# Attention phase, VectorE: the memory cell's denominators and division move behind the next step's minima, its statistics one step later and ahead of the output

## The chip, the cores and the metric

The kernel runs on one core of a Trainium2 chip. A core has five engines with instruction streams of their own, which wait for each other through semaphores alone: TensorE (PE) multiplies matrices, VectorE (DVE), ScalarE (ACT) and GpSimd (POOL) compute on tiles in SBUF, the first two of them also on PSUM, and SyncE (SP) issues DMAs. The metric is device time in microseconds from launch to end; less is better.

## The reference, cut to what matters

One decoder layer with three token mixers. The one that the change touches is an mLSTM, a matrix memory, which each of four heads reads like this (for a query row t, in chunks):

```
num = inter[..., None] * einsum('bthd,bhde->bthe', q, c) + einsum('btsh,bshe->bthe', wq, v)
den = inter * einsum('bthd,bhd->bth', q, n) + sum(wq, axis=2)
h = num / maximum(abs(den), exp(-m_t))[..., None]
...
h = o_gate * h
mu = mean(h, axis=-1, keepdims=True)
var = mean(square(h - mu), axis=-1, keepdims=True)
return (h - mu) * rsqrt(var + LN_EPS) * norm_w
```

The other two mixers are softmax attentions with three sets of scores, called sel, win and fox below. All the mixers' outputs are then merged, projected, normalised and sent through 16 experts.

## The kernel before, in words

The program is a row of phases with barriers between them: projections, attention, the merge of the branches, the routing and the experts. The change is in `attention`.

Its work is 48 units: three kinds (sel, win, fox), eight tiles of 128 queries each in a list order (`tiles`), two pairs of heads. A loop over steps v = -2 to 48 runs on every engine, and each engine writes its own part of each step down in a fixed order. In step v PE computes the scores of unit v+2, turns the exponentials of unit v (transposes in groups of four, through three PSUM banks), multiplies the values of unit v-1, turns the rest of unit v and as the last of its transposes the unit's `ratio`, and then does one task of the memory (`misc`). DVE in step v takes the reciprocal of the sums of unit v (`attn_inv`), the minima of unit v+2 (`maxima`: it adds the bias to the scores and keeps the least, tile `attn_least`), copies group 1 of the turned unit v out of PSUM (`copies`), multiplies the output of unit v-1 (`outputs`), and does DVE's part of the task. ACT copies the other groups, takes the exponentials of unit v+2 once their minima are there, and copies out what `ml_t` has turned. POOL spreads the reciprocals into the ratios of unit v, gates and normalises the memory's output, and adds finished outputs up.

The memory has three tasks for each tile t of 128 rows: `ml_s` (products of keys and queries, which DVE multiplies by the decays into `attn_w`), `ml_o` (the value products, which DVE puts together in `attn_num`) and `ml_t` (PE turns the finished `attn_y`, ACT copies it out). `ml_o` of t = 0 to 7 stands in steps 4, 6, 9, 12, 15, 18, 21 and 24, `ml_t` in steps 7, 10, 13, 16, 19, 22, 25 and 26. Between them lie, on DVE, the denominators (L1867 to L1869) and the division (L1872, `attn_y`); on POOL the gate, in the step after `ml_o` (`gate_output`, L1939); on DVE the statistics (L1889, L1894, L1896 `attn_ve`); on POOL the normalisation, two steps after `ml_o` (`normalise`: the power L1944, then L1946 and L1948), after the ratios of that step and ahead of the addition (L1958). `ml_t` waits for the normalised y (`y_ready`).

The semaphores that matter here: PE may not overwrite a PSUM slot of scores or of a task until the minima or the task's readers are done with it (`slot_free`), and the turn of a ratio waits for POOL (`ratio_done`).

Of the kernel before, what the change touches and what calls it, by code (L numbers as in the profile page):

```python
# [24 lines left out]
PT = SEQ // P  # L25
# [202 lines left out]
class Side:  # L228
# [6 lines left out]
    def upto(self, u):  # L235
        while self.next is not None and SIDE_FROM + STEP_AT[self.next] <= u:
            self.next = next(self.program, None)
# [1279 lines left out]
def attention(k, z, zg, tb, a, br):  # L1517
# [94 lines left out]
    with st, nc.Block() as block:  # L1612
# [157 lines left out]
        def _(dve):  # L1770
            nchain = [0]

            def chain(ins):

                nchain[0] += 1
                ins.then_inc(s["chain"], 1)
                dve.wait_ge(s["chain"], nchain[0])
# [26 lines left out]
            def copies(u):  # L1804
                for g in range(ngroups[u]):
                    if by_vector(g):
                        dve.wait_ge(s["turned"], groups_upto(u) + g + 1)
                        if u >= 2:
                            dve.wait_ge(s["pv_mm"], u - 1)
                            dve.wait_ge(s["out_done"], u - 1)  # L1810
                        t = turns_of(u, g)
                        nc.vector.tensor_copy(b["probs_t"][:, u % 2, t[0]:t[-1] + 1, :].rearrange("p n q -> p (n q)"), k.ps[bank_of[u, g]][:, 0:len(t) * P]).then_inc(s["dve_copied"], 1)
# [15 lines left out]
            def bc(t):  # L1828
                return t.unsqueeze(2).to_broadcast([P, H, HD])

            def misc(n):
                kind, t = tasks[n]
                X, Y = XY(n)
                if kind not in by_dve:
                    return
                dve.wait_ge(s["misc_mm"], n + 1)
                if kind == "cmp_s":
                    cs = b["cmp_s"]
                    dve.wait_ge(rs["table_loaded"], 16)
                    for e in range(2):  # L1840
                        nc.vector.tensor_tensor(cs[:, :, e:H:2, :], (X, Y)[e][:, :].rearrange("p (i x j) -> p i x j", i=PT, x=2),
                                                k.c("cmp_bias").rearrange("p (i h j) -> p i h j", i=PT, h=H)[:, :, e:H:2, :], ALU.add).then_inc(s["misc_dve"], 1)
                    dve.wait_ge(s["misc_dve"], upto(by_dve, n + 1))
                    chain(nc.vector.tensor_reduce(b["cmp_max"][:, :, :], cs[:, :, :, :], AX.X, ALU.max))
                    chain(nc.vector.tensor_scalar(b["cmp_max"][:, :, :], b["cmp_max"][:, :, :], FLOOR, None, ALU.max))
                    flat = cs[:, :, :, :].rearrange("p i h j -> p (i h) j")
                    nc.vector.tensor_tensor(flat, flat, b["cmp_max"][:, :, :].rearrange("p i h -> p (i h)").unsqueeze(2).to_broadcast([P, PT * H, 32]), ALU.subtract).then_inc(s["cmp_shift"], 1)
                elif kind == "ml_s":
                    dve.wait_ge(s["e_masked"], t + 1)
                    for e in range(2):  # L1850
                        nc.vector.tensor_tensor(b["w"][:, t % 2, e:H:2, :], (X, Y)[e][:, 0:2 * P].rearrange("p (x q) -> p x q", x=2), decay(t)[:, e:H:2, :], ALU.mult).then_inc(s["misc_dve"], 1)
                else:
                    num = b["num"][:, t % 2]
                    intra = X[:, 0:H * VW1].rearrange("p (h d) -> p h d", h=H)
                    if t == 0:
                        nc.vector.tensor_copy(num[:, :, :], intra).then_inc(s["misc_dve"], 1)
                    else:
                        for e in range(2):
                            c0 = (4 * VW1, 0)[e]
                            nc.vector.tensor_tensor(num[:, e:H:2, :], (X, Y)[e][:, c0:c0 + 2 * VW1].rearrange("p (x d) -> p x d", x=2),  # L1860
                                                    a["inter"][:, t, e:H:2].unsqueeze(2).to_broadcast([P, 2, VW1]), ALU.mult).then_inc(s["inter_done"], 1)
                        dve.wait_ge(s["inter_done"], 2 * t)
                        nc.vector.tensor_tensor(num[:, :, :], num[:, :, :], intra, ALU.add).then_inc(s["misc_dve"], 1)
                    dve.wait_ge(s["misc_dve"], upto(by_dve, n + 1))
                    den, den2 = b["den"][:, t % 2, 0, :], b["den"][:, t % 2, 1, :]
                    d = num[:, :, HD]
                    chain(nc.vector.scalar_tensor_tensor(den, d, -1.0, d, ALU.mult, ALU.max))  # L1867
                    chain(nc.vector.tensor_tensor(den, den, a["exp_neg_m"][:, t, :], ALU.max))
                    chain(nc.vector.reciprocal(den2, den))  # L1869
                    if t >= 4:  # L1870
                        dve.wait_ge(s["misc_mm"], tasks.index(("ml_t", t - 4)) + 1)
                    nc.vector.tensor_tensor(b["y"][:, t % 4], num[:, :, 0:HD], bc(den2), ALU.mult).then_inc(s["y_done"], 1)  # L1872

            def cmp_normalise():
                cs = b["cmp_s"]
# [8 lines left out]
            def statistics(t):  # L1884

                y = b["y"][:, t % 4]
                dve.wait_ge(s["og_done"], t + 1)
                for h in range(H):
                    nc.vector.bn_stats(b["stats"][:, h, :], y[:, h, :]).then_inc(s["st_done"], 1)  # L1889
                dve.wait_ge(s["st_done"], 2 * H * t + H)  # L1890
                if t >= 2:
                    dve.wait_ge(s["y_ready"], t - 1)
                for h in range(H):
                    nc.vector.bn_aggr(b["mv"][:, t % 2, h, :], b["stats"][:, h, :]).then_inc(s["st_done"], 1)  # L1894
                dve.wait_ge(s["st_done"], 2 * H * (t + 1))
                nc.vector.tensor_scalar(b["ve"][:, t % 2, :], b["mv"][:, t % 2, :, 1], EPS, None, ALU.add).then_inc(s["ve_done"], 1)  # L1896

            stats_at = {step_of["ml_o", t] + 1: t for t in range(PT)}
            for v in steps:
                if 0 <= v < NU:  # L1900
                    dve.wait_ge(s["exped"], 2 * (v + 1))
                    nc.vector.reciprocal(b["inv"][:, v, :], b["sums"][:, v, :]).then_inc(s["inverted"], 1)
                if v + 2 < NU:
                    maxima(v + 2)
                if 0 <= v < NU:
                    copies(v)
                if v >= 1:
                    outputs(v - 1)
                if v == step_of["cmp_s", 0] + 1:
                    cmp_normalise()  # L1910
                if v in stats_at:
                    statistics(stats_at[v])
                if v in task_at:
                    misc(task_at[v])

# [1078 lines left out]
```

## Time and profile before

| what | value |
|---|---|
| time, median of 3 runs | 1499.23 us (1496.45 to 1501.51) |
| the profiled execution's own time | 1497.76 us |
| its span, from the first to the last instruction | 1496.1 us |
| PE matmul busy | 1363.6 us, 91% |
| PE weight loads busy | 1184.2 us, 79% |
| DVE busy | 612.0 us, 41% |
| ACT busy | 515.8 us, 34% |
| POOL busy | 367.6 us, 25% |

All the numbers below come from the profiled execution. The shares are averages over phases with different limits; in the attention phase the engines hand work to each other in every step, so how much an instruction matters is read from who waits for whom there. The granted clock is the share of full speed that TensorE's clock had in a stretch.

### The profile page before, as it was taken

The page shows a single profiled execution, that of the slowest core. Times are in us where ns is not written, and L with a number is a line of the kernel's source. Part 1 is how long each engine was busy: PE and PEld are TensorE (multiplying, and loading weights), DVE is VectorE, ACT ScalarE, POOL GpSimd, SP SyncE. Part 2 cuts the span into 40 slices and gives each one's busy share as a digit, 9 for nine tenths or more (in the row PEclk, how much of TensorE's full clock was granted, in tenths as well). Part 3 has the DMA queues.
Part 4 walks back from the last instruction along what each step waited for, and adds up shares of the span by engine and source line. Part 5 has one row for each costly group of instructions (what it writes and reads, how often), then busy time and mean ns, then how long its engine had stood idle before and what let it go on. Part 6 is the DMA issues. An engine that isn't in the chain of part 4 may idle for free. (4 is left out here: it accounts for less than half of the span.)

```text
span 1496.1 us, 23663 instructions
## 1 busy us (share of the span) xinstructions
PE 1363.6 (91%) x8917; PEld 1184.2 (79%) x8917; DVE 612.0 (41%) x1593; ACT 515.8 (34%) x962; POOL 367.6 (25%) x463
## 2 busy tenths in 40 slices
PE   4999999999999999978988978979985999999965
PEld 3999999999898989965665658968875888888832
DVE  6222212222423224035676657863553333333327
ACT  5421221132121231126555655540002333433336
POOL 5211150020202000001443213631133322322217
PEclk9999999999999999979999998989995999999988
DMA  7254394163624222954004018762107887788965
GB/s 212 64 165 148 113 251 124 53 171 82 184 72 143 64 68 79 187 179 91 1 2 159 19 42 258 228 231 81 68 29 198 234 290 256 256 277 277 324 232 193
DMA packets 188962, 228.29 MB, mean 153 GB/s; under 512 B 47606, under 2 KB 157302, under 8 KB 187486
## 3 DMA queue, kind: packets, MB, share of 16 engines
q1 hardware_dynamic: 176270, 186.25, 41.4%
q0 software_dynamic: 12592, 40.71, 8.7%
q8 instruction: 63, 1.03, 0.3%
q14 instruction: 37, 0.30, 0.1%
HBM read 167.89 MB, written 60.19 MB: 152 GB/s over the span
## 5 line engine op out<-in xcount | busy, mean ns | idle before, releaser
L1255 PE MATMUL psum<-proj_x_hi,proj_w_hi 128*128 128x362 f32 (+1 forms) x1056 | 358.5, 339 | 1.7 <-POOL proj_x_lo L1461 1.2
L1255 PE MATMUL psum<-proj_x_lo,proj_w_hi 128*128 128x362 f32 (+1 forms) x1056 | 348.4, 330 | 0.0
L1255 PE MATMUL psum<-proj_x_hi,proj_w_lo 128*128 128x362 f32 (+1 forms) x1056 | 348.2, 330 | 0.0
L1255 PEld LDWEIGHTS psum<-proj_x_hi,proj_w_hi 128*128 128x128 f32 x1056 | 200.8, 190 | 8.7 <-POOL proj_x_lo L1461 2.5
L1255 PEld LDWEIGHTS psum<-proj_x_lo,proj_w_hi 128*128 128x128 f32 x1056 | 200.8, 190 | 0.0
L1255 PEld LDWEIGHTS psum<-proj_x_hi,proj_w_lo 128*128 128x128 f32 x1056 | 200.5, 190 | 0.0
L1380 DVE TENSOR_TENSOR proj_w_lo<-proj_w_raw,proj_w_hi 128x1024 fp32r<-128x1024 f32 x44 | 54.5, 1238 | 273.8 <-ACT proj_w_hi L1288 273.7
L1317 ACT ACTIVATE proj_sig<-psum,proj_bias 128x362 f32<-128x362 f32 (+1 forms) x72 | 40.4, 564 | 247.9 <-PE psum L1255 231.4
L2809 PEld LDWEIGHTS psum<-moe_xgt,expert_gate_w 128*128 128x128 f32 x512 | 83.2, 190 | 13.1 <-issue 13.1
L2809 PE MATMUL psum<-moe_xgt,expert_gate_w 128*128 128x192 f32 x512 | 90.1, 329 | 0.7 <-ACT moe_xgt L2854 0.7
L2809 PE MATMUL psum<-moe_xgt,expert_up_w 128*128 128x192 f32 x512 | 88.4, 326 | 0.0
L2809 PEld LDWEIGHTS psum<-moe_xgt,expert_up_w 128*128 128x128 f32 x512 | 84.1, 190 | 0.0
L1335 ACT ACTIVATE proj_feat<-psum,proj_bias 128x362 f32<-128x362 f32 (+1 forms) x51 | 28.6, 565 | 156.2 <-PE psum L1255 153.6
L2005 ACT ACTIVATE attn_scores<-attn_scores,attn_least 128x640 f32<-128x640 f32 (+7 forms) x96 | 71.1, 745 | 23.2 <-DVE attn_least L1800 23.1
L2764 POOL DMA_INDIRECT expert_rows<-moe_y_out,moe_idx_to x32 | 47.3, 1478 | 110.0 <-ACT moe_y_out L2872 105.1
L1999 ACT COPY attn_probs_t<-psum 128x512 f32<-128x512 f32 (+2 forms) x94 | 46.4, 512 | 73.2 <-PE psum L1697 73.0
L1697 PEld LDWEIGHTS psum<-const,attn_scores 128*128 128x128 f32 x408 | 45.5, 146 | 31.4 <-issue 19.1
L1697 PE MATMUL psum<-const,attn_scores 128*128 128x128 f32 x408 | 64.1, 292 | 3.2 <-ACT attn_probs_t L1999 3.1
L2901 DVE TENSOR_TENSOR moe_wd_lo<-expert_down_w,moe_wd_hi 128x2048 fp32r<-128x2048 f32 x16 | 36.7, 2292 | 70.5 <-ACT moe_wd_hi L2859 70.5
L2117 PE MATMUL psum<-merge_br_hi,merge_branch_w_hi 128*128 128x364 f32 (+1 forms) x144 | 50.7, 352 | 15.1 <-DVE merge_br_lo L2160 12.9
L2205 POOL TENSOR_TENSOR merge_whole<-merge_whole,merge_part 128x362 f32<-128x362 f32 (+1 forms) x48 | 51.8, 1110 | 48.7 <-DVE merge_part L2188 48.7
L2282 PE MATMUL psum<-mix_w_hi,y_hi 128*128 128x512 f32 (+1 forms) x144 | 58.8, 408 | 1.6 <-DVE mix_w_lo L2359 1.6
(479 smaller groups left out, 2402.4 us busy)
## 6 DMA issues: line engine op xcount, KB each, us to landing
proj_w_raw<-in_w_in SPq DMA_DIRECT2D x43, 512.0 KB, 5.0
expert_gate_w<-in_moe_w_gate SPq DMA_DIRECT2D x16, 1024.0 KB, 5.6
expert_up_w<-in_moe_w_up SPq DMA_DIRECT2D x16, 1024.0 KB, 11.3
expert_down_w<-in_moe_w_down SPq DMA_DIRECT2D x16, 1024.0 KB, 8.1
merge_sig<-gate_scratch SPq DMA_DIRECT2D x24, 544.0 KB, 3.9
gate_scratch<-proj_sig SPq DMA_DIRECT2D x48, 181.0 KB, 2.0
feature_scratch<-proj_feat SPq DMA_DIRECT2D x13, 512.0 KB, 3.0
token_scratch<-proj_tok SPq DMA_DIRECT2D x10, 512.0 KB, 4.8
```

The lines of the kernel that those rows point to most:

```text
L1255: mm = nc.tensor.matmul(k.ps[u % RING][:, 0:w], b[wt][:, x % 2, kk, :], b[xx][:, kk, a0:a0 + w], start=(kk == 0 and i == 0), stop=(kk == K ...
L1317: nc.scalar.activation(b["sig"][:, nsig % SIG, 0:w], ps[:, 0:w], ACT.Identity, bias=b["bias"][:, x:x + 1]).then_inc(s["evac_done"], 1)
L1380: nc.vector.tensor_tensor(b["w_lo"][:, x % 2], b["w_raw"][:, x % RAW], b["w_hi"][:, x % 2].bitcast(F32), ALU.subtract).then_inc(s["w_lo_do ...
L1697: mm = nc.tensor.transpose(k.ps[bank_of[u, g]][:, n % 4 * P:(n % 4 + 1) * P], src, k.c("ident"))
L1999: nc.scalar.copy(b["probs_t"][:, u % 2, t[0]:t[-1] + 1, :].rearrange("p n q -> p (n q)"), k.ps[bank_of[u, g]][:, 0:len(t) * P]).then_inc(s ...
L2005: nc.scalar.activation(row, row, ACT.Exp, bias=b["least"][:, u, npieces[u] - 1, e:e + 1], scale=-1.0, accum_out=b["sums"][:, u, e:e + 1]). ...
L2117: mm = nc.tensor.matmul(k.ps[u % 8][:, 0:w], b[f"branch_w_{ww}"][:, g % 2, kk, :], b[f"br_{rr}"][:, 2 * m + kk, a0:a0 + w], start=(kk == 0 ...
L2205: nc.gpsimd.tensor_tensor(dst, dst, b["part"][:, x % PARTS_AHEAD, 0:w], ALU.add).then_inc(s["summed"], 1)
L2282: mm = nc.tensor.matmul(k.ps[2 * (t % 2) + half][0:r, :], y[yy][:, kk, t * P:t * P + r], b[ww][:, kk, half * 512:(half + 1) * 512], start= ...
L2764: nc.gpsimd.indirect_dma_start(k.y_dram, bass.IndirectOffsetOnAxis(ap=b["idx_to"][0:n, x, j:j + 1], axis=0), b["y_out"][0:n, x, j, :], Non ...
L2809: mm = nc.tensor.matmul(k.ps[fh][:, c0:c0 + CAP], wt[:, x, kk, fh * P:(fh + 1) * P], b["xgt"][:, x, kk, :], start=(kk == 0), stop=(kk == K ...
L2901: nc.vector.tensor_tensor(b["wd_lo"][:, x], ew["wd"][:, x], b["wd_hi"][:, x].bitcast(F32), ALU.subtract).then_inc(s["wd_lo_done"], 1)
```

## The change

DVE's denominators and division of tile t leave the end of `misc` and become a function `divide`, which runs in the next step after the minima and ahead of the copy of group 1. The statistics of t run one step later than before, two steps after `ml_o`, and now ahead of the output instead of behind it. What is computed is the same, and the other engines' programs are unchanged.

```diff
@@ -1861,15 +1861,19 @@
                                                     a["inter"][:, t, e:H:2].unsqueeze(2).to_broadcast([P, 2, VW1]), ALU.mult).then_inc(s["inter_done"], 1)
                         dve.wait_ge(s["inter_done"], 2 * t)
                         nc.vector.tensor_tensor(num[:, :, :], num[:, :, :], intra, ALU.add).then_inc(s["misc_dve"], 1)
-                    dve.wait_ge(s["misc_dve"], upto(by_dve, n + 1))
-                    den, den2 = b["den"][:, t % 2, 0, :], b["den"][:, t % 2, 1, :]
-                    d = num[:, :, HD]
-                    chain(nc.vector.scalar_tensor_tensor(den, d, -1.0, d, ALU.mult, ALU.max))
-                    chain(nc.vector.tensor_tensor(den, den, a["exp_neg_m"][:, t, :], ALU.max))
-                    chain(nc.vector.reciprocal(den2, den))
-                    if t >= 4:
-                        dve.wait_ge(s["misc_mm"], tasks.index(("ml_t", t - 4)) + 1)
-                    nc.vector.tensor_tensor(b["y"][:, t % 4], num[:, :, 0:HD], bc(den2), ALU.mult).then_inc(s["y_done"], 1)
+
+            def divide(t):
+
+                num = b["num"][:, t % 2]
+                dve.wait_ge(s["misc_dve"], upto(by_dve, tasks.index(("ml_o", t)) + 1))
+                den, den2 = b["den"][:, t % 2, 0, :], b["den"][:, t % 2, 1, :]
+                d = num[:, :, HD]
+                chain(nc.vector.scalar_tensor_tensor(den, d, -1.0, d, ALU.mult, ALU.max))
+                chain(nc.vector.tensor_tensor(den, den, a["exp_neg_m"][:, t, :], ALU.max))
+                chain(nc.vector.reciprocal(den2, den))
+                if t >= 4:
+                    dve.wait_ge(s["misc_mm"], tasks.index(("ml_t", t - 4)) + 1)
+                nc.vector.tensor_tensor(b["y"][:, t % 4], num[:, :, 0:HD], bc(den2), ALU.mult).then_inc(s["y_done"], 1)
 
             def cmp_normalise():
                 cs = b["cmp_s"]
@@ -1895,21 +1899,24 @@
                 dve.wait_ge(s["st_done"], 2 * H * (t + 1))
                 nc.vector.tensor_scalar(b["ve"][:, t % 2, :], b["mv"][:, t % 2, :, 1], EPS, None, ALU.add).then_inc(s["ve_done"], 1)
 
-            stats_at = {step_of["ml_o", t] + 1: t for t in range(PT)}
+            divide_at = {step_of["ml_o", t] + 1: t for t in range(PT)}
+            stats_at = {step_of["ml_o", t] + 2: t for t in range(PT)}
             for v in steps:
                 if 0 <= v < NU:
                     dve.wait_ge(s["exped"], 2 * (v + 1))
                     nc.vector.reciprocal(b["inv"][:, v, :], b["sums"][:, v, :]).then_inc(s["inverted"], 1)
                 if v + 2 < NU:
                     maxima(v + 2)
+                if v in divide_at:
+                    divide(divide_at[v])
                 if 0 <= v < NU:
                     copies(v)
+                if v in stats_at:
+                    statistics(stats_at[v])
                 if v >= 1:
                     outputs(v - 1)
                 if v == step_of["cmp_s", 0] + 1:
                     cmp_normalise()
-                if v in stats_at:
-                    statistics(stats_at[v])
                 if v in task_at:
                     misc(task_at[v])
 
```

On DVE, at the end of step 24 (`ml_o` of t = 7) and in step 25, the rows were these (L1863 puts `attn_num` together, L1902 is the reciprocal that opens a step, the two ISA rows on L1800 are one minimum, L1812 is the copy of group 1, L1826 the output):

```order
L1863 TENSOR_TENSOR attn_num<-attn_num,psum 128x260
L1867 SCALAR_TENSOR_TENSOR attn_den<-attn_num 128x4
L1868 TENSOR_TENSOR attn_den<-attn_den,exp_neg_m 128x4
L1869 RECIPROCAL attn_den<-attn_den 128x4
L1872 TENSOR_TENSOR attn_y<-attn_num,attn_den 128x256
L1902 RECIPROCAL attn_inv<-attn_sums 128x2
L1800 ISA attn_scores,attn_least<-psum,ahead_bias 128x384
L1800 ISA attn_least 128x1
L1800 ISA attn_scores,attn_least<-psum,ahead_bias 128x384
L1800 ISA attn_least 128x1
L1812 COPY attn_probs_t<-psum 128x512
L1826 TENSOR_TENSOR attn_out<-psum,attn_probs_t 128x128
```

and now they are:

```order
L1863 TENSOR_TENSOR attn_num<-attn_num,psum 128x260
L1907 RECIPROCAL attn_inv<-attn_sums 128x2
L1800 ISA attn_scores,attn_least<-psum,ahead_bias 128x384
L1800 ISA attn_least 128x1
L1800 ISA attn_scores,attn_least<-psum,ahead_bias 128x384
L1800 ISA attn_least 128x1
L1871 SCALAR_TENSOR_TENSOR attn_den<-attn_num 128x4
L1872 TENSOR_TENSOR attn_den<-attn_den,exp_neg_m 128x4
L1873 RECIPROCAL attn_den<-attn_den 128x4
L1876 TENSOR_TENSOR attn_y<-attn_num,attn_den 128x256
L1812 COPY attn_probs_t<-psum 128x512
L1826 TENSOR_TENSOR attn_out<-psum,attn_probs_t 128x128
```

The reciprocal and the minima of step 25 moved ahead of the denominators and the division (L1871 to L1876 now), and the statistics no longer follow the output of step 25.

On DVE, from the copy of group 1 of step 25 to the reciprocal that opens step 26, the rows were these:

```order
L1812 COPY attn_probs_t<-psum 128x512
L1826 TENSOR_TENSOR attn_out<-psum,attn_probs_t 128x128
L1889 BN_STATS attn_stats<-attn_y 128x6 x4
L1894 BN_AGGR attn_mv<-attn_stats 128x2 x4
L1896 TENSOR_SCALAR attn_ve<-attn_mv 128x4
L1902 RECIPROCAL attn_inv<-attn_sums 128x2
```

Further on in step 26, from its last minimum to the reciprocal that opens step 27, they were these:

```order
L1800 ISA attn_scores,attn_least<-psum,ahead_bias,attn_least 128x512
L1800 ISA attn_least 128x1
L1812 COPY attn_probs_t<-psum 128x384
L1826 TENSOR_TENSOR attn_out<-psum,attn_probs_t 128x128
L1902 RECIPROCAL attn_inv<-attn_sums 128x2
```

and at that place in step 26 they are now:

```order
L1800 ISA attn_scores,attn_least<-psum,ahead_bias,attn_least 128x512
L1800 ISA attn_least 128x1
L1812 COPY attn_probs_t<-psum 128x384
L1893 BN_STATS attn_stats<-attn_y 128x6 x4
L1898 BN_AGGR attn_mv<-attn_stats 128x2 x4
L1900 TENSOR_SCALAR attn_ve<-attn_mv 128x4
L1826 TENSOR_TENSOR attn_out<-psum,attn_probs_t 128x128
L1907 RECIPROCAL attn_inv<-attn_sums 128x2
```

The statistics (L1893 to L1900 now) moved out of step 25 into step 26, between its copy and its output.

## Rows read from the trace of the kernel before

**Rows 1.** Waits, 700 to 890 us: who waited for whom, total, times, longest.

```profile
PE psum L1679 <- DVE attn_least L1800: 1.0, 2, 0.6
ACT attn_scores L2005 <- DVE attn_least L1800: 5.9, 9, 1.3
```

**Rows 2.** Order of time, t = 7: start, duration, engine, line, tiles, count, [idle before].

```profile
804.93 0.59 DVE L1889 BATCH_NORM_STATS2 attn_stats<-attn_y 128x6 f32<-128x64 f32 x4
...
805.98 0.17 DVE L1896 TENSOR_SCALAR attn_ve<-attn_mv 128x4 f32<-128x4 f32 x1
...
806.65 1.02 POOL L1944 TENSOR_TENSOR attn_rstd<-attn_ve,const 128x4 f32<-128x4 f32 x1
...
808.91 0.46 POOL L1958 TENSOR_TENSOR branch_t<-branch_t,attn_out 128x128 f32<-128x128 f32 x1
809.39 0.55 DVE L1812 COPY attn_probs_t<-psum 128x384 f32<-128x384 f32 x1
...
810.08 0.44 PE L1754 MATMUL psum<-const,attn_y 128*128 128x128 f32 x2
...
811.80 1.13 PE L1679 MATMUL psum<-kwin_t,ahead_nq 64*128 64x512 f32 x4 [0.86 <-ACT branch_t L2020]
```

**Rows 3.** Order of time at t = 0, steps 4 to 6.

```profile
702.81 1.77 PE L1679 MATMUL psum<-ahead_ksel,ahead_nq 64*128 64x512 f32 x8
...
703.38 0.17 DVE L1867 SCALAR_TENSOR_TENSOR attn_den<-attn_num 128x4 f32<-128x4 f32 x1
...
703.98 0.68 DVE L1872 TENSOR_TENSOR attn_y<-attn_num,attn_den 128x256 f32<-128x256 f32 x1
...
707.29 1.04 ACT L2005 ACTIVATE attn_scores<-attn_scores,attn_least 128x896 f32<-128x896 f32 x1 [1.17 <-DVE attn_least L1800]
...
707.31 0.70 PE L1679 MATMUL psum<-ahead_ksel,ahead_nq 64*128 64x256 f32 x4 [0.59 <-DVE attn_least L1800]
```

**Rows 4.** Order of time at t = 3, steps 13 to 15.

```profile
750.27 0.83 ACT L2005 ACTIVATE attn_scores<-attn_scores,attn_least 128x640 f32<-128x640 f32 x1 [1.31 <-DVE attn_least L1800]
...
752.57 1.13 PE L1679 MATMUL psum<-kwin_t,ahead_nq 64*128 64x512 f32 x4 [1.69 <-ACT branch_t L2020]
...
757.59 1.13 PE L1679 MATMUL psum<-kwin_t,ahead_nq 64*128 64x512 f32 x4 [0.72 <-DVE attn_w L1851]
```

**Rows 5.** Order of time at t = 6: copy of step 23, ratios and turn of step 24.

```profile
796.43 0.28 DVE L1812 COPY attn_probs_t<-psum 128x128 f32<-128x128 f32 x1
...
797.92 0.40 POOL L1928 TENSOR_TENSOR attn_ratio<-z_gates,attn_inv 128x128 f32<-128x128 f32 x1 [1.48 <-DVE attn_inv L1902]
...
799.43 0.27 PE L1697 MATMUL psum<-const,attn_ratio 128*128 128x128 f32 x1
```

**Rows 6.** The same copies and turns at t = 2 and t = 5.

```profile
738.53 0.69 DVE L1812 COPY attn_probs_t<-psum 128x512 f32<-128x512 f32 x1
...
742.75 0.27 PE L1697 MATMUL psum<-const,attn_ratio 128*128 128x128 f32 x1
...
781.55 0.69 DVE L1812 COPY attn_probs_t<-psum 128x512 f32<-128x512 f32 x1
...
785.75 0.27 PE L1697 MATMUL psum<-const,attn_ratio 128*128 128x128 f32 x1
```

**Rows 7.** The longest of PE's waits, 812.9 to 893 us, in total, times, longest.

```profile
PE psum L1697 <- ACT attn_probs_t L1999: 2.2, 3, 1.3
```

**Rows 8.** PE's order of time, steps 7 and 8, and stretches: busy, granted clock, DMA.

```profile
716.50 1.89 PE L1713 MATMUL psum<-attn_probs_t,z_values 128*64 128x128 f32 x28
...
722.68 0.70 PE L1679 MATMUL psum<-ahead_ksel,ahead_nq 64*128 64x256 f32 x4 [2.11 <-ACT branch_t L2020]
...
724.30 3.08 PE L1713 MATMUL psum<-attn_probs_t,z_values 128*64 128x128 f32 x28
...
723.00:727.00 4.00, 4.00 (x35) 3.35 (x33) 1.19 (x5) 2.43 (x5) 2.80 (x5) 0.58 0.00 0
753.00:757.00 4.00, 3.87 (x39) 2.55 (x35) 2.54 (x7) 1.55 (x3) 2.17 (x4) 1.00 0.00 0
```

## The prediction

> **What bounds the kernel now.** I read the busy times by stretch first, to see which part of the span the edited code lies in: the eight denominators and divisions run between 703 and 803 us, in the attention phase. Then the table of waits of that part, to see whether the minima of VectorE (DVE), tile attn_least, hold anybody: TensorE (PE) waited for them for 1.0 us in 2 places, ScalarE (ACT) for 5.9 us in 9 [rows 1]. So DVE is rarely late for PE itself, and only some of the eight places can gain. Then I walked the order of time, engine by engine, through each of the eight places; the prediction is that walk. What the reader is to see in it: PE, ACT and GpSimd (POOL) each take their instructions in a fixed order, one step after the other, so a late semaphore holds all that is queued behind the instruction that waits for it. And POOL's order is not edited: in step v it runs the ratios of v, then (two steps after an ml_o) the normalisation, then an addition, then the ratios of v+1, which PE turns as the last transpose of step v+1.
>
> I name the eight places by t (ml_o of t in step 4, 6, 9, 12, 15, 18, 21, 24).
>
> **What is moved, and its cost.** Nothing is added or removed, and no DMA is moved; the same 4 + 9 instructions run eight times. Denominators and division took 1.28 us at t=0, from 703.38 to 704.66 [rows 3], and the statistics 1.22 us (804.93 to 806.15). POOL's part after them, from the start of the power to the end of the addition, takes 2.72 us (806.65 to 809.37), with y ready 2.3 us after the start [rows 2].
>
> *Edit 1, the division behind the minima.* Each time the minima of the next step start up to 1.28 us sooner, or as soon as their scores are there, and the copy of group 1, which followed the minima at once, comes where it came before. That is worth something where ACT or PE waited for these minima.
> - t=0: the division ended at 704.66, the minima after it let ACT start its exponentials at 707.29, after 1.17 us idle, and PE its next scores at 707.31 [rows 3]. The first half of their scores is there about 0.9 us before 704.66 (estimate: half of the 1.77 us from 702.81 [rows 3]), so both start 0.9 sooner, and ACT, then PE, are the chain from there to ml_o of step 6: **-0.9**, more than PE's own wait of 0.59 because the ratio turn ahead of it was late by the division too.
> - t=3: ACT's exponentials at 750.27 came after 1.31 us idle; ACT then copies the memory's output, for which PE stands until 752.57 (1.69 idle) [rows 4]. The minima end 1.0 sooner. But the statistics now stand in step 14 ahead of the output and of the decay product attn_w, for which PE waited until 757.59 [rows 4]; my walk has that product 0.3 late in the shifted order: **-0.7**.
> - t=1, 2, 4, 7: PE or ACT come last, not the minima: 0. In t=5 and 6 some 0.4 or less each is won by the same chain as in t=3 (estimate); it is inside the net values below.
> Bounds of this edit: 0, and all that PE and ACT waited for the minima there, 1.0 + 5.9 = 6.9 us [rows 1]. I take 1.6, nearer to 0, since the wait of one engine is mostly not on the chain.
>
> *Edit 2, the statistics one step later.* They used to end at the end of step v+1, before POOL reached the normalisation in step v+2. Now they run in step v+2 itself, behind its copy. Counted from the end c of that copy: statistics 1.2, POOL's 2.7, the next ratios 0.4 [rows 2, 5], so the ratios of step v+3 are there at c + 4.3. As the statistics no longer stand ahead of that copy, it comes 0.2 to 0.6 earlier than its row, as soon as its transposes are done: c = 738.6 for t=2, 781.7 for t=5, 796.3 for t=6, where the rows have 739.2, 782.2 and 796.7 [rows 5, 6]. PE turned these ratios at 742.75, 785.75 and 799.43 [rows 5, 6]; now it can at 742.95, 786.05 and 800.7 (t=4, the middle one of three alike, has no row here):
> - t=2, 4, 5: **+0.2, +0.4, +0.3**, the three within 0.5 us of each other. For t=0, 1, 3 the ratios are there before PE asks.
> - t=6: PE goes straight from the turn at 799.43 to the value products of ml_o 7, so **+1.3**. In the profile POOL had 1.48 us idle before these ratios [rows 5]; that cover is gone.
> - t=7 is the place that counts. Its transposes ml_t stand only two steps after ml_o (three or four for the others), in step 26, the step in which the statistics now run. The copy ends at 809.94, so the statistics at 811.1, and POOL has y ready 2.3 us after 811.15, at 813.45. PE did these transposes at 810.08 [rows 2]. It now waits 3.4 us there, with the scores of step 27 and all else behind. ACT's copy of them, on which the second part of these scores waits, moves to 814.0 to 814.6, so PE's 811.80 [rows 2] becomes 814.66: **+2.9**, the 0.9 us that PE already waited there being the only cover.
>
> From there to the end of the phase PE waited for other engines for 3.0 us in all, most of it (2.2, in 3 places) for ACT's copies of what PE itself had turned [rows 7]; such waits move along, so I take nothing back (the bound: 2.9 less 2.2). The next phase starts behind a barrier: what attention loses, the end loses.
>
> *The clock.* After PE had stood 2.11 us until 722.68 [rows 8], the granted clock of 723 to 727 was 0.58, that is partly at 1.2 instead of 2.4 GHz, and 28 value products took 3.08 us where 28 a step before took 1.89 [rows 8]. After the wait of 1.69 us until 752.57 [rows 4] it was full, 1.00 from 753 to 757 [rows 8]. The new wait of 3.4 us is nearer to the first: I take **+1.2** (3.08 less 1.89); the ends are 0 and 2.4 (twice). The Trainium skill (TensorE: Matmul & The Clock Gate, section "What's actually happening") says that the throttled state is the default and recent activity releases it; by that rule a longer idle calls for the fall, and the sum is 4.7; where it does not come, 3.5. The trace has both outcomes, after 2.11 us and after 1.69.
>
> **Sum.** -0.9 - 0.7 + 0.2 + 0.4 + 0.3 + 1.3 + 2.9 = +3.5, with the clock +4.7 us. The profiled execution took 1497.76 us (its span 1496.1), so it becomes 1502.5. Its time lies 1.5 under the median of 1499.23; the median becomes 1503.9, or 0.31% slower. A measurement of this kernel can tell about 0.3%, 4.5 us, from no change, so the forecast lies on that bound.
>
> **Rivals.**
> 1. *The clock stays full* in step 26: +3.5, median 1502.7. For it: the wait of 1.69 us. Against it: the one of 2.11 us.
> 2. *No change*: POOL's delay is absorbed, because 2.2 us of PE's later waits [rows 7] shrink by as much as it comes later. Then 5.1 less 2.2 meet the gains of 1.6: +1.3, median 1500.5. For it: those waits are there. Against it: their releasers wait for PE in turn.
> 3. *Faster*: the waits for the minima are on the chain wherever they stand, through ACT's exponentials more than in PE's own row. Then all 6.9 us go, POOL's small delays sink into that, and with +2.9 for step 26 the sum is -4.0, median 1495. It decides from the point where the gains pass the losses of 5.1 without the clock, three quarters of those waits. For it: ACT waited nine times, and at t=0 and t=3 PE stood behind ACT. Against it: at t=1, 2, 4 and 7 ACT came to its exponentials from copies that waited for PE.
> 4. *Dearer*: the clock falls twice, and the delays of t=2 to t=6 are each 0.5 larger, as DVE gets to the statistics later than I have it: +4.7 + 1.2 + 2 = 8, median 1507.
>
> **How the numbers follow.** Forecast (loss in steps 23 to 27 outweighs the gains, clock falls once) 0.47; rival 1 0.20; rival 2 0.15; rival 3 0.07; rival 4 0.11. The runs before spread from 1496.45 to 1501.51, so a median can be off by 1 to 2 us. Slower by over 0.3%: somewhat over half of the forecast, all of rival 4, a third of rival 1: 0.46. Within 0.3%: the rest of the forecast, most of rival 1, rival 2: 0.47. Faster: 0.07. Range: from the low side of rival 2 (1500.5 less 1 of spread) to the dear end (+8 with 1 of spread, 1508.5); it leaves out rival 3 and about half of what lies at either end. The forecast's own range is 1502 to 1506.
>
> **What would show it.** In the profile after: PE idle some 3.4 us before the transposes of attn_y in step 26, ended by POOL attn_y, and a granted clock under 1 behind it; PE idle over 1 us before the ratio turn of step 24, ended by POOL attn_ratio; POOL's power starting right after DVE's attn_ve and not after the ratios; ACT's exponentials in steps 5 and 13 with no idle before them for attn_least. The row of PE waiting for attn_least gets shorter, the rows of PE waiting for POOL attn_ratio and attn_y longer. The prediction is wrong if the wait of step 26 is under 2 us, if the ratios of step 24 are on time, or if attention's length changes by more than these places together, which would mean that a chain I left at 0 (t=1, 2, 4) moved.

## The result and the profile after

The changed kernel took 1510.53 us (median of 5 runs, 1505.31 to 1511.36), the kernel before 1497.14 beside it: a ratio of 1.0063 (95% interval 1.0043 to 1.0083), that is 9.4 us slower (6.4 to 12.4). The two medians lie 13.4 us apart; the ratio with its interval is what the rest goes by. The sum had +4.7, and the range ended at 1508.5, below the median. So the sign was forecast, and the size was half of what came.

In the page of the changed kernel's profile (own time 1505.31 us) DVE, ACT and POOL are as busy as before, and PE is 5.0 us busier with the same matmuls (1363.6 us before). So the time went into waits and a slower clock:

```profile
span 1503.6 us, 23663 instructions
...
PE 1368.6 (91%) x8917; PEld 1185.1 (79%) x8917; DVE 610.2 (41%) x1593; ACT 515.6 (34%) x962; POOL 367.4 (24%) x463
```

The spans can't be compared as they are: attention starts up to 8 us earlier or later from profile to profile, through the phase ahead of it. I measure from PE's ratio turn of step 4 to that of step 23, on to that of step 28 (the late places t = 6 and 7), and on to step 47. First the kernel before, in stretches cut at these turns (start:end, length, busy times, and behind POOL's the granted clock), then the changed kernel:

```profile
699.62:795.46 95.84, 84.02 (x762) 59.72 (x762) 65.23 (x294) 52.04 (x137) 37.32 (x70) 0.96 0.01 2
795.46:817.74 22.28, 19.78 (x185) 13.61 (x184) 16.07 (x67) 13.05 (x32) 7.92 (x16) 1.00 0.71 262
817.74:888.18 70.44, 67.75 (x635) 46.83 (x633) 46.71 (x204) 46.20 (x112) 15.88 (x41) 1.00 0.08 22
```

```profile
696.40:790.01 93.61, 82.37 (x761) 58.38 (x762) 63.26 (x285) 52.08 (x137) 35.82 (x67) 0.98 0.01 2
790.01:823.68 33.67, 27.57 (x185) 18.33 (x184) 17.41 (x76) 12.95 (x32) 9.54 (x18) 0.75 0.51 176
823.68:894.12 70.44, 67.76 (x635) 46.85 (x634) 46.69 (x204) 46.18 (x112) 15.88 (x41) 1.00 0.07 20
```

Attention grew from 188.56 to 197.72 us, by 9.16, close to the timed difference. All of it lies in steps 23 to 28, which took 11.39 us more at a clock of 0.75; the steps ahead are 2.23 shorter, those behind the same to 0.01 us.

The waits of the changed kernel from 697 to 816 us answer to [rows 1]. (The ACT row of [rows 1] is that of the edited steps, 700 to 812 us; read to 890 us it is 14.1 us in 16 places.)

```profile
ACT attn_scores L2012 <- DVE attn_least L1800: 3.6, 7, 1.1
...
PE psum L1754 <- POOL attn_y L1955: 3.0, 1, 3.0
...
PE psum L1697 <- POOL attn_ratio L1935: 2.1, 4, 1.5
...
PE psum L1679 <- DVE attn_least L1800: 0.9, 2, 0.6
```

ACT waits 2.3 us less for the minima, PE hardly less. New is one wait of PE of 3.0 us for the normalised y, and one of 1.5 among those for the ratios.

The order of time of the changed kernel at t = 6 and t = 7 answers to [rows 2, 5], and its turns of step 24, 25 and 26 can be followed:

```profile
790.99 0.28 DVE L1812 COPY attn_probs_t<-psum 128x128 f32<-128x128 f32 x1
...
792.23 0.17 DVE L1900 TENSOR_SCALAR attn_ve<-attn_mv 128x4 f32<-128x4 f32 x1
...
792.48 1.02 POOL L1951 TENSOR_TENSOR attn_rstd<-attn_ve,const 128x4 f32<-128x4 f32 x1 [3.82 <-DVE attn_ve L1900]
...
795.60 0.33 PE L1697 MATMUL psum<-const,attn_ratio 128*128 128x128 f32 x1 [1.45 <-POOL attn_ratio L1935]
...
806.39 2.06 PE L1679 MATMUL psum<-kwin_t,ahead_nq 64*128 64x512 f32 x4 [1.64 <-ACT branch_t L2027]
...
810.10 0.56 DVE L1812 COPY attn_probs_t<-psum 128x384 f32<-128x384 f32 x1 [0.18 <-PE psum L1697]
...
811.62 0.17 DVE L1900 TENSOR_SCALAR attn_ve<-attn_mv 128x4 f32<-128x4 f32 x1
...
811.87 1.02 POOL L1951 TENSOR_TENSOR attn_rstd<-attn_ve,const 128x4 f32<-128x4 f32 x1 [7.35 <-DVE attn_ve L1900]
...
814.31 0.66 PE L1754 MATMUL psum<-const,attn_y 128*128 128x128 f32 x2 [3.00 <-POOL attn_y L1955]
```

POOL's power starts right behind attn_ve in both places. PE turns the ratios 4.33 us after the end of the copy (791.27 to 795.60; the walk had 4.3), and y 3.65 us after it (810.66 to 814.31; the walk had it ready after 3.5). And PE's own work is slower: the four score products at 806.39, those of step 26, took 2.06 us, where before they took 1.13, as those of step 27 did [rows 2]. The wait of 1.64 us ahead of them is not new. Before, the row was:

```profile
806.86 1.13 PE L1679 MATMUL psum<-kwin_t,ahead_nq 64*128 64x512 f32 x4 [1.64 <-ACT branch_t L2020]
```

The stretches of the changed kernel show why the products are slower (columns as above):

```profile
790.00:795.60 5.60, 4.15 (x41) 2.69 (x40) 5.01 (x24) 2.86 (x6) 3.04 (x6) 1.00 0.01 1
795.60:803.00 7.40, 7.40 (x42) 5.83 (x44) 3.48 (x13) 2.27 (x6) 1.70 (x4) 0.54 0.46 135
803.00:806.40 3.40, 1.76 (x21) 1.23 (x19) 0.87 (x6) 2.19 (x7) 0.59 (x2) 0.99 1.01 364
806.40:810.00 3.60, 3.60 (x12) 1.84 (x13) 1.43 (x4) 0.47 (x1) 0.00 (x0) 0.53 1.00 401
810.00:813.00 3.00, 1.31 (x21) 1.06 (x20) 1.89 (x12) 1.75 (x5) 1.13 (x2) 1.00 0.44 179
813.00:820.50 7.50, 6.19 (x29) 3.63 (x29) 2.50 (x9) 2.28 (x6) 2.26 (x5) 0.54 0.54 189
```

Behind the waits of 1.45 and 1.64 us, and from within the one of 3.00 us on, the clock is at about half, 1.2 GHz. Estimated from the rows, (1 - clock) / 0.5 x length, these stretches are 6.8, 3.4 and 6.9 us long, 17 in all. In the rows of before the clock is full there, behind the wait of 1.64 us too.

Where the change was to win, at t = 0 and t = 3, the changed kernel shows this, against [rows 3, 4]:

```profile
699.60 1.77 PE L1679 MATMUL psum<-ahead_ksel,ahead_nq 64*128 64x512 f32 x8
...
700.88 0.69 DVE L1800 CUSTOM_DVE_ANT_0 attn_scores<-psum,ahead_bias 128x512 f32<-128x512 f32 x1 [0.68 <-PE psum L1679]
...
703.54 1.05 ACT L2012 ACTIVATE attn_scores<-attn_scores,attn_least 128x896 f32<-128x896 f32 x1 [1.09 <-DVE attn_least L1800]
...
744.03 0.83 ACT L2012 ACTIVATE attn_scores<-attn_scores,attn_least 128x640 f32<-128x640 f32 x1 [0.34 <-DVE attn_least L1800]
...
746.32 1.13 PE L1679 MATMUL psum<-kwin_t,ahead_nq 64*128 64x512 f32 x4 [1.33 <-ACT branch_t L2027]
...
751.68 1.13 PE L1679 MATMUL psum<-kwin_t,ahead_nq 64*128 64x512 f32 x4 [1.05 <-DVE attn_w L1851]
```

At t = 3 ACT's idle shrank from 1.31 to 0.34 us and PE's from 1.69 to 1.33; attn_w comes later by 0.33 (1.05 for 0.72). At t = 0 ACT still stands 1.09 us: the minima now wait 0.68 for PE, since their first scores are there 1.28 us after PE began them, not 0.9.

### The profile page after: what moved, and what is told of

The parts are those of the page before. It is cut to its first block and busy times, and to the rows that moved or that the text cites. A ratio compares the mean times of both kernels' runs of the same rounds, so it can differ in the third digit from the quotient of the medians.

```text
span 1503.6 us, 23663 instructions
## 1 busy us (share of the span) xinstructions
PE 1368.6 (91%) x8917; PEld 1185.1 (79%) x8917; DVE 610.2 (41%) x1593; ACT 515.6 (34%) x962; POOL 367.4 (24%) x463
## 3 DMA queue, kind: packets, MB, share of 16 engines
q8 instruction: 63, 1.03, 0.3%
```

## The experiments

My theory was that the moved statistics make PE stand in steps 24 and 26, and that this brings the half clock, which costs more than the waits. One rival was that the loss lies in the waits and in chains I left at 0, with the clock falling at random. Another was that the division's move is part of the loss. The lengths are those of the stretches above; steps 4 to 23 carry what the clock does early, too. Ratios are with their 95% interval, from 9 to 12 runs against 17 to 33 of before (the changed kernel's from 5 against 5). The intervals of most neighbours in the table overlap, so the parts of the loss are told apart by the lengths, not by the times.

| kernel | ratio to before | 4 to 23 | 23 to 28 | 28 to 47 | sum, us |
|---|---|---|---|---|---|
| before / profiled again | 1 | 95.84 / 97.47 | 22.28 / 22.28 | 70.44 / 72.00 | 188.56 / 191.75 |
| changed / again | 1.0063 (1.0043 to 1.0083) | 93.61 / 96.25 | 33.67 / 33.63 | 70.44 / 70.44 | 197.72 / 200.32 |
| division alone | 0.9984 (0.9966 to 1.0003) | 93.01 | 22.29 | 70.44 | 185.74 |
| division alone, again | 0.9980 (0.9965 to 0.9996) | 94.60 | 22.28 | 72.01 | 188.89 |
| statistics alone | 1.0042 (1.0019 to 1.0065) | 99.77 | 29.62 | 70.44 | 199.83 |
| statistics alone, again | one run | 97.79 | 29.23 | 70.44 | 197.46 |
| last two early | 0.9996 (0.9979 to 1.0013) | 95.91 | 22.28 | 70.44 | 188.63 |
| late t = 6 alone | 1.0028 (1.0014 to 1.0042) | 92.96 | 28.27 | 71.96 | 193.19 |
| late t = 7 alone | 1.0001 (0.9988 to 1.0014) | 93.01 | 27.38 | 70.44 | 190.83 |
| busy in both waits | 1.0023 (1.0002 to 1.0043) | 93.58 | 26.95 | 70.44 | 190.97 |
| busy in step 24 | 1.0041 (1.0023 to 1.0058) | 93.60 | 29.67 | 70.43 | 193.70 |
| busy in step 26 | 1.0028 (1.0006 to 1.0050) | 93.60 | 31.31 | 72.00 | 196.91 |

**Division alone**: the changed kernel, with the statistics back in the step after `ml_o`, behind the output.

```diff
-            stats_at = {step_of["ml_o", t] + 2: t for t in range(PT)}
+            stats_at = {step_of["ml_o", t] + 1: t for t in range(PT)}
...
-                if v in stats_at:
-                    statistics(stats_at[v])
...
+                if v in stats_at:
+                    statistics(stats_at[v])
```

> Edit 1 alone: denominators and division behind the next step's minima, the statistics where they were, at the end of step v+1. Measured as the length from the ratio turn of step 4 to that of step 47 (188.56 us before, 197.72 after the change) and as the time. Theory (the loss is the statistics, the division wins): 186 to 187.5 us, no granted clock under 1 between 730 us and the end of attention, time 1 to 3 us under the kernel before, which is hardly to be told from no change. Rival (the division behind the minima makes the copies and y late and is the loss, or a part of it): 190 us or more, time at least 2 us over the kernel before.

It had 185.74, 0.3 under the band, and steps 23 to 28 are as before. Taken alone the division wins. That is net of a cost which the changed kernel does not have: a wait of PE for the ratios of step 20, behind which the clock is full (1.00 from 776 to 788 us).

```profile
775.75 0.33 PE L1697 MATMUL psum<-const,attn_ratio 128*128 128x128 f32 x1 [1.10 <-POOL attn_ratio L1935]
```

The step up to that turn took 4.88 us here, 3.81 before and 3.85 in the changed kernel. Why the late statistics take this wait away was not looked into.

**Statistics alone**: the kernel before, so with the denominators and the division in `misc`, and only the statistics moved.

```diff
-            stats_at = {step_of["ml_o", t] + 1: t for t in range(PT)}
+            stats_at = {step_of["ml_o", t] + 2: t for t in range(PT)}
...
+                if v in stats_at:
+                    statistics(stats_at[v])
...
-                if v in stats_at:
-                    statistics(stats_at[v])
```

> Edit 2 alone: the statistics one step later and ahead of the output, denominators and division where they were. Theory: PE waits over 3 us for POOL attn_y in step 26 and over 1 us for the ratios of step 24, the clock falls there as in the changed kernel; length from the ratio turn of step 4 to that of step 47 198 to 200 us, time 9 to 13 us over the kernel before (0.6 to 0.9%). Rival (the loss comes from both edits together, or from the division): 188 to 191 us, time within 3 us of the kernel before.

It had 199.83, which is in the band, but not by the way that was forecast. Its time is 6.3 us over the kernel before, not 9 to 13. Steps 23 to 28 took 7.34 us more than before, not 11.39: the two waits are there (1.46 and 3.44 us), but the clock falls only at the wait of step 26. The other 4 us of the loss there came only with the division moved as well, with the half clock behind the wait of step 24; what is known of that stands at the end of the next section. The rest of the 199.83 lies ahead of step 23, at a clock of 0.93; whether that belongs to the order was asked below.

**Last two early**: only t = 6 and 7 keep the place behind the output, one step after `ml_o`.

```diff
+            stats_at = {step_of["ml_o", t] + 2: t for t in range(PT - 2)}
+            early_at = {step_of["ml_o", t] + 1: t for t in (PT - 2, PT - 1)}
...
+                if v in early_at:
+                    statistics(early_at[v])
```

> The changed kernel, but the statistics of t=6 and t=7 alone back at the end of step v+1, behind the output. Theory (steps 24 and 26 carry the whole loss, the other six places win about 2 us together): length from step 4's to step 47's ratio turn 186 to 187.5 us, no clock under 1 after 730 us, time 1 to 3 us under the kernel before. Rival (the loss is spread over the eight places, or comes from the statistics standing ahead of the output): 191 us or more, time over that of the kernel before by 3 us or more.

Steps 23 to 28 are back at 22.28: without these two tiles late there is no loss there. The sum is over 187.5 by 1.1, since the clock was 0.95 ahead of step 23, where the changed kernel, whose program is the same up to step 22, had 0.98. So "no clock under 1 after 730 us" failed as well (0.89 from 785 to 800 us), and so did the time: 0.6 us under the kernel before, and not told from it.

**Late t = 6 alone, late t = 7 alone**: the other way round, one of the two late (the second edit has 7 for 6).

```diff
+            stats_at = {step_of["ml_o", t] + 2: t for t in range(PT) if t == 6}
+            early_at = {step_of["ml_o", t] + 1: t for t in range(PT) if t != 6}
...
+                if v in early_at:
+                    statistics(early_at[v])
```

> Length from the ratio turn of step 4 to that of step 47: 188.6 us before, 197.7 with the whole change, 185.7 with the division's move alone. Here the division is moved, and of the statistics those of t = 6 alone, so only the ratios of step 24 come late. Theory A (a wait of PE of some 1.5 us is already enough to bring the half clock, as in the changed kernel at 796 us): the wait is there, and a half-clock stretch begins within 2 us behind it; 189.5 to 191.5. Theory B (the half clock needs the two late places together, or the wait of 3 us of step 26): the wait is there, clock full from 785 to 815 us; 187.0 to 187.6. If the step does not matter at all: 185.7.

> The division is moved, and of the statistics those of t = 7 alone, so only the transposes of step 26 come late, by a wait of PE of about 3 us. Theory A (each wait brings its own fall of the clock): the step costs 2.4 to 2.9, and a half-clock stretch behind it 1.5 to 3 more; 189.6 to 191.6. Theory B (the fall of step 26 in the changed kernel was the consequence of the fall at 796 us, which made everything behind it late): the wait without a fall; 188.1 to 188.6.

Theory A holds in both: steps 23 to 28 grew by 5.99 and by 5.10 us, with a half clock at the one new wait of each. (The sum of the first is over its band by 1.7, of which 1.52 came between steps 28 and 47.) In the first a second stretch follows the old wait of 1.64 us, as in the changed kernel (0.62 from 810.50 to 815.00 us); in the second it does not. With the clock full up to it, the wait of step 26 is 3.44 us, as forecast. The order of time with t = 7 alone late, and its stretches:

```profile
810.83 0.66 PE L1754 MATMUL psum<-const,attn_y 128*128 128x128 f32 x2 [3.44 <-POOL attn_y L1958]
```

```profile
796.00:809.50 13.50, 9.75 (x99) 7.10 (x95) 8.24 (x39) 6.88 (x19) 3.00 (x6) 1.00 0.76 268
809.50:816.50 7.00, 5.67 (x25) 3.26 (x27) 2.43 (x9) 1.76 (x4) 2.28 (x5) 0.51 0.71 266
```

**Busy waits**: the changed kernel with transposes of a constant added, whose results are overwritten, so that PE works while it would wait: 12 ahead of the ratio turn of step 24, 26 ahead of the turns of y in step 26; both, or one of the two.

```diff
+                            for _ in range(12 if u == step_of["ml_o", PT - 1] else 0):
+                                nc.tensor.transpose(k.ps[bank_of[u, g]][:, n % 4 * P:(n % 4 + 1) * P], k.c("ident"), k.c("ident"))
...
+                    for _ in range(26 if t == PT - 1 else 0):
+                        nc.tensor.transpose(X[:, 0:P], k.c("ident"), k.c("ident"))
```

> The changed kernel, with 12 idle transposes of the identity on PE ahead of its wait for the ratios of step 24 and 26 ahead of its wait for y in step 26, into PSUM columns that are overwritten right after; they fill most of both waits, whose ends POOL sets, so they should lengthen nothing by more than 0.3 us. Theory (the clock is about half of the loss): the clock stays at 1 from 790 to 825 us, length from step 4's to step 47's ratio turn 190 to 192 us instead of 197.72, time about 6 us under the changed kernel. Rival (the waits alone are the loss, and low clock under waits costs nothing): 197 to 198 us, time like the changed kernel's.

> The changed kernel with 12 transposes into a bank whose content is overwritten right behind them, ahead of the ratio turn of step 24 alone, so that PE does not stand there. With them in both places the length was 191.0, without any 197.7. Theory A (each wait brings its own fall): no half clock from 790 to 804 us, but one behind the wait of step 26; 192.5 to 195. Theory B (the first fall brings the later ones): clock full through step 27; 190.5 to 191.5.

> The changed kernel with 26 transposes whose result is overwritten, ahead of the transposes of attn_y of step 26 alone. Theory A (each wait brings its own fall): the half-clock stretch at about 796 us stays and the ones behind 810 go; 193 to 195.5. Theory B (the first fall brings the later ones): 195.5 to 197.7, with half clock at 796 and again behind 810 us.

With both, in order of time and in stretches:

```profile
797.36 0.33 PE L1699 MATMUL psum<-const,attn_ratio 128*128 128x128 f32 x1 [0.16 <-POOL attn_ratio L1939]
...
804.96 1.13 PE L1679 MATMUL psum<-kwin_t,ahead_nq 64*128 64x512 f32 x4 [1.64 <-ACT branch_t L2031]
...
811.61 0.44 PE L1758 MATMUL psum<-const,attn_y 128*128 128x128 f32 x2 [0.37 <-POOL attn_y L1959]
```

```profile
796.00:800.00 4.00, 3.84 (x33) 2.95 (x32) 1.50 (x7) 1.68 (x5) 1.71 (x4) 1.00 0.01 2
...
806.50:810.00 3.50, 3.50 (x42) 3.16 (x41) 2.87 (x16) 2.32 (x5) 0.75 (x1) 1.00 1.02 411
...
813.00:817.00 4.00, 4.00 (x31) 2.15 (x30) 2.48 (x10) 2.19 (x5) 0.82 (x2) 1.00 0.86 307
```

POOL's results come no sooner: PE turns the ratios 5.61 us after the turn of step 23 (5.59 in the changed kernel) and y 3.57 us after the end of step 26's copy (3.65). And yet steps 23 to 28 take 26.95 us instead of 33.67. So of the 11.39 us lost there, 4.67 are the waits and 6.72 the clock. The time agrees: a ratio of 1.0023 instead of 1.0063. With one wait filled the other's fall stays: 26.95 + 2.72 with step 24 filled, 26.95 + 4.36 with step 26 filled. The two add up to 7.1, about the 6.7 of both together, so theory A holds again. (The sum with step 26 filled, 196.91, lies in theory B's band; 1.56 of it came between steps 28 and 47, and the clock was full behind the filled wait, which B did not have.)

The middle one of the three stretches is the first one's consequence, though. With step 24 filled the clock stays full behind the wait of 1.64 us (at 808.14 us), up to the wait of step 26:

```profile
800.50:814.80 14.30, 9.26 (x89) 6.73 (x89) 7.39 (x35) 6.77 (x18) 4.58 (x9) 1.00 0.80 283
814.80:822.00 7.20, 7.13 (x33) 4.13 (x33) 2.86 (x11) 2.84 (x7) 1.12 (x4) 0.53 0.69 239
```

All 14 profiles have this wait of 1.64 us, and the half clock followed it in the four that also fell behind the wait of step 24 (changed, twice, late t = 6 alone, busy in step 26), and in no other. So the 4.4 us of step 24 are two stretches, and those of step 26 one.

**Second profiles** of the kernels that carry the argument, the division alone timed again as well.

> The kernel before, profiled a second time. Theory A (the half-clock stretch of step 7, at 713 us in the first profile, belongs to the order with the division in the task, since both profiles with that order have it and none of the eight with the division moved has): a half-clock stretch begins 13 to 14.5 us after the ratio turn of step 4, and the length from there to the ratio turn of step 47 is 188 to 189. Theory B (it fell there by chance of the run): no stretch there, 186.4 to 187.4.

> The changed kernel, profiled a second time. Theory A (the falls are brought by the waits of steps 24 to 26): half-clock stretches begin within 2 us behind the wait of step 24 and at the wait of step 26 again, none behind step 7; length 196.5 to 198.5. Theory B (where the clock falls is chance): other places, 191 to 196.

> The statistics' move alone, profiled a second time: its first profile had a length of 199.8 and five half-clock stretches, more than its measured ratio of 1.0042 (6.3 us) would say. If that profile was a dear one, this one lies at 194 to 197, with fewer stretches before step 23; if the order itself brings them, at 199 to 200.5 with the same five places.

> The division's move alone, profiled again and timed in five rounds. If its gain of 2.8 us in the first profile belongs to the order: length 185.6 to 186.2 and a ratio of 0.9975 to 0.9990 whose interval lies below 1. If part of it was the chance of one profile: 187 or more, ratio 0.9990 to 1.0005.

What they separated is what an order brings and what a run does. In the changed kernel steps 23 to 28 came out alike, 33.67 and 33.63, and the two waits read 1.45 and 3.00 both times. So in these steps the falls are not chance of the run. Its sum of 200.32 is over the band, for falls ahead of step 23. The half clock in step 7 I had taken for a trait of the order before, since both profiles with the division in `misc` had it and none of the first eight without. The second profile of before has it again, but so have those of the changed kernel and of the division alone. That falsifies theory A of the first of these expectations; the length of 191.75 is over the bands of both its theories. The stretch of step 7 in the first profile of the division alone, then in its second, and further on in the second a stretch behind step 28:

```profile
709.30:713.30 4.00, 4.00 (x51) 3.33 (x48) 3.66 (x16) 1.88 (x7) 2.79 (x6) 1.00 0.00 0
```

```profile
706.50:710.50 4.00, 4.00 (x30) 3.02 (x30) 3.30 (x13) 2.04 (x7) 2.73 (x6) 0.57 0.00 0
...
843.00:847.00 4.00, 4.00 (x27) 2.86 (x26) 1.83 (x9) 2.17 (x7) 0.21 (x1) 0.57 0.11 33
```

The latter is worth 1.57 us (72.01 less 70.44). The statistics alone had 197.46, 0.5 over the band for a dear first profile, which it was by 2 us ahead of step 23 (99.77 to 97.79); the loss in steps 23 to 28 is there again, and so is one of 1.95 ahead of them (97.79 to 95.84), where the changed kernel lost 0.60 to the division alone, net of the 1.03 that it saves in the step up to the turn of step 20. The division alone, with 188.89, fell into the second band by its length, and into the first by its time: 0.9980, whose interval lies below 1. It beats both kernels, by 3.0 us (0.6 to 5.3) against the one before; its first timing, 0.9984, did not reach that by itself.

## Why the prediction came out as it did

- **t = 0, -0.9**: measured -0.5 (PE's turn of step 5 relative to that of step 4). The step that failed is the estimate that half the scores are there half-way through: it is 1.28 us into them, not 0.9.
- **t = 3, -0.7**: -0.6, from 0.9 won in steps 13 and 14 and 0.3 lost behind attn_w.
- **t = 2, 4, 5: +0.2, +0.4, +0.3**: +0.2, +0.4 and +0.4 (the turns of steps 12, 18 and 21 against those ahead of them).
- Together, without the early half clocks: -0.7 forecast. The changed kernel took 0.60 more than the division alone up to step 23 (93.61 and 93.01, both at a clock of 0.98), and the division alone 1.24 less than before (94.60 and 95.84, both at 0.96): -0.64. These pairs have their half clocks in the same steps.
- **t = 6, +1.3**: from the turn of step 23 to that of step 24 there are now 5.59 us instead of 3.97, +1.6, and where the clock stays full 0.2 more up to the turn of step 25. The walk had the copy of step 23 0.4 earlier; it ends 1.26 us after that step's turn, as before (1.25).
- **t = 7, +2.9**: with the waits filled there are 7.79 us from the turn of step 26 to that of step 27 instead of 4.94, +2.85. The wait was forecast at 3.4 and is 3.44 where the clock is full up to it; in the changed kernel 3.00, since PE reaches it late.
- So the waits and gains sum to -0.64 + 4.67 = +4.0, where the sum had +3.5. The mechanism, its places and its order were right, and so were the tests named for it, but for two: ACT's exponentials in steps 5 and 13 still wait for the minima, by 1.09 and 0.34 us, and PE's row for attn_least went from 1.0 to 0.9 only.
- **The clock, "I take +1.2 ... the ends are 0 and 2.4 (twice)", is the term that was mis-sized**: 6.7 us in steps 23 to 28. It was wrong in three ways. I let only the wait of 3.4 us bring a fall; the one of 1.45 us in step 24, which I had in the sum as +1.3, brought two stretches and the dearer loss, 4.0 to 4.4 us. I counted one line's matmuls (3.08 less 1.89) as the price, where everything PE does in the stretch is slower: a stretch of 3.4 us is worth 1.57 by the row above. Nor is the 1.89 a full-clock price, since the clock was 0.50 until 716.5 us, and 24 such products took 1.53 where it was 1.00. And the stretches were 6.8, 3.4 and 6.9 us long. 17 us at half would take 8.5 us from a PE that is never idle; 6.7 were measured. The Trainium skill (TensorE: Matmul & The Clock Gate, section "Terms") prices throttled time as that time by one less the clock's ratio; that estimate is the same 8.5, an upper bound here.
- Attention's length changed by 9.16 us, more than the whole sum (4.7), which the prediction names as a sign of being wrong. It would have put that down to a chain left at 0; the runs show the clock instead.
- 4.0 + 6.7 is 10.7; the first profiles differ by 9.16, since the half clock of step 7 was in the profile of before and not in that of the changed kernel, worth about 1.6. The timed +9.4 (6.4 to 12.4) holds both.
- Of the rivals the first (clock full) and the second (absorbed) fall with the stretches of steps 23 to 28, where nothing was given back: steps 28 to 47 took 70.44 in both. The third was right in its sign for the division taken alone, but not in its size: ACT's waits for the minima shrank by 2.3 us, not by all. The fourth, the clock falling twice, is nearest, but not by its way: the delays of t = 2 to 5 were not larger.
- With idle transposes in the two waits the clock stayed at 1.00 in all three rows, though POOL's results came no sooner. The Trainium skill (TensorE: Matmul & The Clock Gate, section "What's actually happening") has full speed as what recent activity releases; the filled waits agree.

Open is why the wait of step 24 brings the half clock. In all four profiles with the division moved and the wait left unfilled it did, and with the wait filled it did not, so there the wait is needed. But in both profiles of the statistics alone it did not, though the wait is 1.45 us too and PE was as busy ahead of it (4.14 of 5.59 us, against 4.15 of 5.60). So the wait is not enough, and two profiles do not show whether the division's place decides it or the run does. The second of these, with the stretches around its wait, and on through the wait of 1.64 us to the fall of step 26:

```profile
794.31:799.90 5.59, 4.14 (x42) 2.68 (x40) 5.00 (x24) 2.86 (x6) 3.04 (x6) 1.00 0.01 1
799.90:804.95 5.05, 5.05 (x52) 4.06 (x53) 2.96 (x13) 2.27 (x6) 1.30 (x3) 1.00 0.38 117
804.95:812.00 7.05, 4.20 (x40) 2.67 (x38) 4.52 (x23) 4.51 (x12) 1.17 (x4) 1.00 1.02 380
812.00:820.50 8.50, 6.27 (x31) 3.69 (x33) 2.50 (x9) 2.36 (x6) 3.18 (x6) 0.60 0.75 280
```

## What to carry to other kernels

When work moves later behind another engine's queue, walk that queue to where TensorE takes its result, and count the wait twice: once as a wait, and once for the clock, at the price of everything TensorE does in the stretch behind it. Every new wait is a candidate, not a certainty: the same 1.45 us cost over 4 us of clock in one order and nothing in another. Two moves in one change should be timed apart and together: here the division's alone gained 2.4 and 3.0 us in two timings, the statistics' alone lost 6.3, and both together lost 9.4. To tell a clock's cost from a wait's, fill the wait with idle matmuls and look at what is left.

## What was not expected of the hardware

The same program, profiled twice, differs by up to 3.2 us in attention alone (before 188.56 and 191.75, division alone 185.74 and 188.89), and it lies where one profile shows half the clock and the other doesn't: steps 23 to 28 of the two pairs repeat to 0.01 us at a clock of 1.00. The places that fell in some profiles only include steps 7, 14 and 22 and a stretch behind step 28; the first and the last of these were worth 1.59 and 1.57 us in the pair of the division alone. The Trainium skill (TensorE: Matmul & The Clock Gate, section "What's actually happening") says that what the gate observes is not reset when a kernel starts, so that the place of a transition varies between runs. These pairs agree in kind, and here whole stretches came and went. A difference of 2 us between two single profiles of this kernel is therefore no evidence, unless the stretches at half clock are the same in both.
